# A decoder step on one NeuronCore: experts in two streams over four equal column groups, and attention outputs weighted as they leave the accumulator

## The chip, the cores and the metric

One core of a Trainium2 chip (trn2) runs the whole step. TensorE (PE) multiplies, and writes to the accumulator PSUM (eight banks B[0] to B[7] of 128 partitions x 512 fp32). VectorE (DVE), ScalarE (ACT) and GpSimd (POOL) work elementwise; SyncE (SP) mostly issues transfers. The engines run side by side and wait for one another by semaphores; 16 DMA engines move the data between HBM and SBUF. The metric is the device time of one execution in microseconds.

## The reference

One decoder layer, all in fp32, for 512 prompt tokens and 8 sampled tokens (520 rows, D = 1024). Behind the input projection, one half of the width goes through a linear recurrence, the other through windowed attention of 8 heads; each half is normalized by its root mean square, scaled by its weights, and both are projected:

```python
mix = jnp.concatenate([rms_norm(y_lru, g_lru), rms_norm(y_att, g_attn)], axis=-1) @ w_out
x = layer_norm(DEEPNORM_ALPHA * x + (1.0 + gt1) * mix, ln1_g, ln1_b)
h = x * (1.0 + sc2) + sh2
f = hier_moe(h, w_group, b_group, w_router, b_router, w_gate, w_up, w_down)
```

`hier_moe` takes for each row the best of 4 groups and in it the best two of 8 experts (32 experts, 1024 to 256 and back):

```python
a = jnp.einsum('btd,edf->btef', h, w_gate)
u = jnp.einsum('btd,edf->btef', h, w_up)
z = jax.nn.silu(a) * u * combine[..., None].astype(a.dtype)
return jnp.einsum('btef,efd->btd', z, w_down).astype(h.dtype)
```

The routing of the given inputs follows from the reference. Rows per expert (1040 in all):

```
group 0, experts 0 to 7:    57  29  51  33 137 103 163  91
group 1, experts 8 to 15:    1  25  10  11  20  18   7  14
group 2, experts 16 to 23:   7  20  40  35  39  37  36  14
group 3, experts 24 to 31:   4   7   9   7   1   7   6   1
```

## The kernel before

All engines' programs are written out by hand, each with its own order; semaphores join them. Three stretches matter.

**End of attention.** Four blocks b of 128 tokens. For each, VectorE masks the scores (`mask_rows`), ScalarE takes exponentials (`exps`), VectorE and GpSimd divide; TensorE (`weigh`) transposes the probabilities, ScalarE copies them out (`evacuate_PT`, PT), and TensorE multiplies by the values into B[6]. `store_O` (VectorE, line 1076) copies B[6] to the second half of yT. After the last block ScalarE squares all of that half (line 795), TensorE sums the squares over the partitions (line 1577), VectorE makes mean squares (1114), multiplies the half by g_attn (1116), and takes the reciprocal of the root (1118), which TensorE transposes (1583) before the output projection `project_out`.

**Routing.** VectorE finds the two experts of each row, and from TensorE's counts how many steps each pair of experts needs; each row gets a slot in a table in HBM, written by ten scatters of GpSimd (line 590) and read back as `idx_all`: for each step and partition the row to fetch and the row of y to write.

**Experts.** The 32 experts are 16 pairs. A step takes one pair and up to 64 rows of each of its two experts: rows of the first on partitions 0 to 63, of the second on 64 to 127. By the counts above pairs 2 and 3 need three steps, the others one: 20 steps, in 5 turns of RING = 4 steps, written out four at a time. In a step n

- GpSimd gathers X of step n+3 (`gather`, lines 608 and 610, four buffers), then waits for y of the step and scatters it (`scatter`, 619 and 621);
- TensorE multiplies gate and up (1680: 8 chunks x 2 experts, each in its own 64 columns of the array), transposes the first half of the next X (1661), transposes z (1687), the second half of X, and multiplies down (1699: 2 x 2 x 2);
- ScalarE and VectorE make z, copy the transposes and copy y out (842, 1297, 844, 836, 1289, 849, 1302).

Each expert has 3 parts of 1 MiB (gate, up, down). Three sets of SBUF hold a pair each. SP loads them in the order of the experts (`load_pair`): gate and up when the last gate/up matmul of the pair that holds the set is done (`gu_ps`), down when its last down matmul is (`y_ps`). Every loop runs to a fixed bound (8 turns); turns above the true number are skipped by a branch. Then GpSimd waits for its transfers, marks (648), and SP loads y (`yy`, line 463) for the weighted sum and the last norm.

## Time and profile before

| | |
|---|---|
| time, median of 3 runs | 663.6 us (662.65 to 664.29) |
| the profiled execution | 662.54 us, its span 660.5 us |
| mean granted TensorE clock | 0.92 of full |
| TensorE busy | 539.1 us, 82% of the span |
| VectorE, ScalarE, GpSimd busy | 35%, 24%, 19% |
| chain that ended last | TensorE 63%, VectorE 12%, DMA 9% |
| moved | 168.97 MB, mean 256 GB/s |
| in slices 27 to 36 of 40 | 411 to 421 GB/s, DMA engines busy without a break |

The page divides the span in 40 slices of 16.5 us. Expert work fills slices 21 to 38. TensorE's busy time is a modelled one, since matmuls overlap; where two rows of it meet, the second starts before the first ends, and the distance of the starts is the better measure. Everything in the profile comes from one execution, 2.0 us longer than its span.

### The profile page before, as it was taken

The numbers are of one execution on the slowest core, as the hardware profiler recorded it, in microseconds if no ns is written. First come the engines' busy times: TensorE is split into PE (matmuls) and PEld (weight loads), VectorE is DVE, ScalarE is ACT, GpSimd is POOL, SyncE is SP. The second block draws the span as 40 slices with busy tenths as digits, with TensorE's granted clock in tenths as the row PEclk, the third lists the DMA queues.
The fourth block names the chain that finished last, engine by engine and source line by source line (L and its number), as shares of the span: only waits on it lengthen the run. The fifth ranks groups of instructions, "written<-read, shape, count | busy, mean of one in ns | idle before, by whom it ended". The sixth has DMA issues, their size and how long they took to land.

```text
span 660.5 us, 7214 instructions
## 1 busy us (share of the span) xinstructions
PE 539.1 (82%) x2420; PEld 274.0 (41%) x2421; DVE 229.9 (35%) x524; ACT 159.1 (24%) x332; POOL 124.3 (19%) x186
## 2 busy tenths in 40 slices
PE   1879999999988799961079899989999978789391
PEld 0458777887434344430033334334333323233130
DVE  0331444323394588998011111111111101011178
ACT  1221444525465111220011111111211101011054
POOL 5020010000543440020621121112112111111000
PEclk9969999999799899986579999999999989789795
DMA  8993945401846812119379968249999999996432
GB/s 276 407 363 136 319 163 195 155 4 32 323 171 228 326 46 89 64 36 389 155 261 405 423 251 328 114 188 417 420 418 420 420 419 421 416 411 226 172 130 98
DMA packets 46004, 168.97 MB, mean 256 GB/s; under 512 B 13178, under 2 KB 22450, under 8 KB 30590
## 3 DMA queue, kind: packets, MB, share of 16 engines
q1 hardware_dynamic: 36682, 146.48, 56.6%
q0 software_dynamic: 8944, 21.87, 9.3%
q8 instruction: 27, 0.44, 0.3%
q10 hardware_dynamic: 340, 0.09, 0.1%
q14 instruction: 11, 0.09, 0.0%
HBM read 165.18 MB, written 18.32 MB: 278 GB/s over the span
## 4 chain that ended last, share of the span: by engine, by line
PE 63%; DVE 12%; DMA 9%; SPq 6%; issue 5%; ACT 3%; POOL 1%; POOLq 0%; DVEq 0%
PE B L1680 18%; PE B L1432 16%; PE B L1699 8%; PE B L1596 5%; DMA wex<-in_w_up 4%; PE B L1369 3%; SPq L372 3%; DMA x_tok<-in_x_sample 2%; PE B L1501 2%; SPq L374 1%; SPq L371 1%; PE B L1661 1%; PE B L1687 1%; PE B L1444 1%; PE B L1527 1%
## 5 line engine op out<-in xcount | busy, mean ns | idle before, releaser
L1680 PE MATMUL B<-wex,XT 128*64 128x512 f32 x640 | 149.7, 618 | 19.2 <-DMA wex<-in_w_up 11.2
L1432 PE MATMUL B<-hT,win 128*128 128x256 f32 (+1 forms) x448 | 104.1, 393 | 2.0 <-DVE hT L953 2.0
L1680 PEld LDWEIGHTS B<-wex,XT 128*64 128x64 f32 x640 | 52.9, 142 | 113.8 <-issue 112.0
L1432 PEld LDWEIGHTS B<-hT,win 128*128 128x128 f32 x448 | 86.2, 195 | 22.5 <-issue 9.3
L1699 PE MATMUL B<-wex,zT 128*64 128x512 f32 x320 | 73.1, 598 | 0.6
L1297 DVE TENSOR_TENSOR z<-silu_g,B 128x256 f32<-128x256 f32 x20 | 8.4, 422 | 162.0 <-ACT silu_g L842 162.0
L1661 PE MATMUL B<-ident,X 128*128 128x128 f32 x168 | 28.4, 294 | 26.8 <-DMA X<-h_dram,gidx 26.8
L1596 PE MATMUL B<-wout,yT 128*128 128x512 f32 x112 | 50.1, 605 | 0.0
L842 ACT ACTIVATE silu_g<-B 128x256 f32<-128x256 f32 x20 | 7.7, 386 | 153.5 <-PE B L1680 153.5
L1302 DVE COPY yo<-B 128x512 f32<-128x512 f32 x20 | 13.8, 692 | 83.1 <-PE B L1699 83.1
L619 POOL COPY sidx<-idx_all 128x1 int32 (+1 forms) x20 | 3.6, 182 | 198.8 <-DVE yo L1302 198.8
L1661 PEld LDWEIGHTS B<-ident,X 128*128 128x128 f32 x168 | 22.7, 196 | 43.1 <-issue 43.1
L1699 PEld LDWEIGHTS B<-wex,zT 128*64 128x64 f32 x320 | 21.2, 136 | 38.7 <-issue 34.3
L1596 PEld LDWEIGHTS B<-wout,yT 128*128 128x128 f32 x112 | 21.5, 195 | 26.6 <-issue 26.6
L1722 PE MATMUL B<-yy,wdiag 128*128 128x512 f32 (+1 forms) x40 | 21.5, 699 | 10.2 <-DMA yy<-y_dram 10.0
L610 POOL DMA_INDIRECT X<-h_dram,gidx x23 | 24.1, 1048 | 20.0 <-POOL gidx L608 18.8
L849 ACT ACTIVATE yo<-B 128x512 f32<-128x512 f32 x20 | 12.0, 598 | 62.2 <-PE B L1699 62.2
L565 POOL TENSOR_SCALAR P<-P,rden 128x256 f32<-128x256 f32 (+1 forms) x16 | 14.4, 914 | 59.4 <-DVE rden L1064 59.4
L1369 PE MATMUL B<-ada,cT 128*32 128x512 f32 x160 | 24.0, 704 | 1.7 <-issue 1.0
L621 POOL DMA_INDIRECT y_dram<-yo,sidx x20 | 20.3, 1016 | 17.3 <-POOL sidx L619 17.3
L1289 DVE COPY XT<-B 128x512 f32<-128x512 f32 x21 | 14.4, 684 | 20.3 <-PE B L1661 20.3
L534 POOL DMA_DIRECT2D ada<-in_w_ada x12 | 6.7, 563 | 77.5 <-PE B L1369 77.5
(327 smaller groups left out, 585.0 us busy)
## 6 DMA issues: line engine op xcount, KB each, us to landing
wex<-in_w_gate SPq DMA_DIRECT2D x32, 1024.0 KB, 16.8
wex<-in_w_up SPq DMA_DIRECT2D x32, 1024.0 KB, 19.3
wex<-in_w_down SPq DMA_DIRECT2D x32, 1024.0 KB, 20.4
ada<-in_w_ada POOLq DMA_DIRECT2D x12, 1024.0 KB, 7.4
ada<-in_w_ada SPq DMA_DIRECT2D x8, 1024.0 KB, 8.2
win<-in_w_in SPq DMA_DIRECT2D x7, 1024.0 KB, 14.0
wout<-in_w_out SPq DMA_DIRECT2D x1, 4096.0 KB, 13.1
yy<-y_dram SPq DMA_DIRECT2D x8, 512.0 KB, 6.7
```

The source lines that it names most:

```text
L372: sp.dma_start(to[:, q, KD * DE:GU], u_).then_inc(got, 16)
L565: pool.tensor_scalar(Pm[b % 3][:, h, keys], Pm[b % 3][:, h, keys], rden[:, b % 2, h:h + 1], None, ALU.mult).then_inc(P_ready, 1)
L610: pool.indirect_dma_start(X[:, j, :], None, h_dram[:, :], bass.IndirectOffsetOnAxis(ap=gidx[:, j:j + 1], axis=0), bounds_check=NT - 1, oob ...
L621: pool.indirect_dma_start(y_dram[:, :], bass.IndirectOffsetOnAxis(ap=sidx[:, j:j + 1], axis=0), yo[:, j, :], None, bounds_check=2 * NT - 1 ...
L1289: dve.tensor_copy(XT[:, s % 2, 0:4, :], B[0][:, :].rearrange("p (k m) -> p k m", m=P)).then_inc(XT_v, 1)
L1369: last = pe.matmul(B[7 if r == 2 else 4][32 * g:32 * g + 32, :], cT[:, k, :], w[:, g * 512:(g + 1) * 512], start=(k == 0), stop=(k == KD - 1))
L1432: last = pe.matmul(B[(q % 2) * 2 + h][:, 0:cn], win[:, n % 3, k, col:col + P], hT[:, k, c0:c0 + cn], start=(k == 0), stop=(k == KD - 1))
L1596: last = pe.matmul(B[2 * g + c][:, :], yT[:, FW * g + f, t * P:(t + 1) * P], wout[:, FW * g + f, c * 512:(c + 1) * 512], start=(f == 0), s ...
L1661: last = pe.transpose(B[half][:, (k % 4) * P:(k % 4 + 1) * P], X[:, j, k::KD], ident[:, :])
L1680: last = pe.matmul(B[2 + j % 2][64 * q:64 * q + 64, :], XT[:, j % 2, k, 64 * q:64 * q + 64], gu[:, :, k, :], start=(k == 0), stop=(k == KD ...
L1699: last = pe.matmul(B[5 + c][64 * q:64 * q + 64, :], zT[:, k, 64 * q:64 * q + 64], wex[pl][:, q, dn:dn + 512], start=(k == 0), stop=(k == 1))
L1722: last = pe.matmul(B[2 * (t % 2) + c][0:n, :], wdiag[0:n, t, e, 0:n], yy[0:n, t, e, c * 512:(c + 1) * 512], start=(e == 0), stop=(e == 1))
```

## The change

**Experts.** Group 0's eight experts are now stream A, one expert a step with up to 64 rows; the other 24 are 12 pairs, stream B, with up to 32 rows of each of the two. A step works on both: lanes 0 and 1 of 32 columns for A's rows 0 to 31 and 32 to 63 (the same weights twice), lanes 2 and 3 for B's two experts. By the counts A needs 1 1 1 1 3 2 3 2 = 14 steps, B 1 1 1 1 1 2 2 2 1 1 1 1 = 15, so the loop has 15. A has two buffers of one expert, B two of a pair (as many bytes as before). The loads not made ahead (6 of A, 10 pairs of B) go out in the order in which they are first needed, A first on a tie; VectorE sorts them. X, XT, yo and the bank of gate/up have one buffer each in place of 4, 2, 4 and 2, and the loops go one step a turn, to a bound of 44.

```diff
-CAP = 64
-NPAIR = NE // 2
-MAXSTEP = (2 * NT + (CAP - 1) * NPAIR) // CAP
-RING = 4
+NA, NB = EPG, (NE - EPG) // 2
+WA, WB = 64, 32
+MAXSTEP = max((2 * NT + (WA - 1) * NA) // WA, (2 * NT + (WB - 1) * NB) // WB)
+MINSTEP = max(NA, NB)
+ABUF, BBUF = 2, 2
...
-            sp.wait_ge(lgT_ps, 2)
-            load_expert(2, 1, 0)
+            sp.wait_ge(x1_stored, 16 * (TT + 1))
+            load_b(0, 0)
+            load_b(0, 1)
             sp.wait_ge(lg_ps, 1)
...
-            load_expert(3, 1, 1)
...
+            load_b(1, 0)
+            sp.wait_ge(X_in, 16)
+            load_b(1, 1)
...
+            with sp.Fori(0, LATER) as n:
+                free = sp.value_load(loads_i[0:1, 1, bass.ds(n, 1)], min_val=1, max_val=MAXSTEP)
...
+                for b in range(BBUF):
+                    with sp.If(place == ABUF + b):
+                        sp.wait_ge(gu_ps, free)
+                        for q in range(2):
+                            later_expert(e + q, wB[b][:, q, :], (True, False), wB_in[b])
+                        sp.wait_ge(y_ps, free)
+                        for q in range(2):
+                            later_expert(e + q, wB[b][:, q, :], (False, True), dB_in[b])
...
+            def one(s):
+                pool.wait_ge(XT_ps, counted(2 * s + 2))
+                gather(s + 1, 2 * s + 1)
+                scatter(s)
...
+            with pool.Fori(MINSTEP, MAXSTEP) as s:
+                with pool.If(nsteps > s):
+                    one(s)
```

```diff
+                for a in range(ABUF):
+                    for b in range(BBUF):
+                        with pe.If(arm == BBUF * a + b):
...
                             for k in range(KD):
-                                for q in range(2):
+                                for g, w in enumerate(lanes(a, b)):
...
-                                    last = pe.matmul(B[2 + j % 2][64 * q:64 * q + 64, :], XT[:, j % 2, k, 64 * q:64 * q + 64],
+                                    last = pe.matmul(B[2][32 * g:32 * g + 32, :], XT[:, k, 32 * g:32 * g + 32],
                                                      gu[:, :, k, :], start=(k == 0), stop=(k == KD - 1))
```

**Attention.** `store_O` multiplies by g_attn (gA, its halves set to the partitions of the heads) while it copies. The squares for the norm are taken by ScalarE from the accumulator, unweighted, block by block, into qT; TensorE's transposes of rs stand behind the rest of the first half's projection as before.

```diff
+            def squares(b):
+                act.wait_ge(O_stored, 2 * (b + 1))
+                act.activation(qT[:, :, b * P:(b + 1) * P], B[6][:, :].rearrange("p (g q) -> p g q", q=P), ACT.Square).then_inc(sq_ready, 1)
             for b in range(TT + 1):
                 if b < TT:
                     exps(b)
+                if b >= 2:
+                    squares(b - 2)
                 if b >= 1:
                     evacuate_PT(b - 1)
-            for f in range(FW, 2 * FW):
-                act.activation(sq[:, f, :], yT[:, f, :], ACT.Square).then_inc(sq_ready, 1)
...
-            for f in range(FW, 2 * FW):
-                dve.tensor_scalar(yT[:, f, :], yT[:, f, :], par[:, 32 + f:33 + f], None, ALU.mult).then_inc(yg_ready, 1)
...
-            pe.wait_ge(sO_stored, 2)
+            pe.wait_ge(sO_stored, 4)
```

Where instructions move, first TensorE's program for one expert step (wex_114 is one of the three weight sets, zT the transposed z), before:

```order
L1680 MATMUL B<-wex_114,XT 64x512 [waits w_in0,XT_a,XT_v]
L1680 MATMUL B<-wex_114,XT 64x512 x15
L1661 MATMUL B<-ident,X 128x128 [waits X_in2]
L1661 MATMUL B<-ident,X 128x128 x3
L1687 MATMUL B<-ident,z 128x128 [waits z_ready]
L1687 MATMUL B<-ident,z 128x128
L1661 MATMUL B<-ident,X 128x128 x4
L1699 MATMUL B<-wex_114,zT 64x512 [waits y_a,ada_in0,y_v,zT_ready]
L1699 MATMUL B<-wex_114,zT 64x512 x7
```

and after, the branch for A's first and B's first buffer (wA_114, wB_116):

```order
L1754 MATMUL B<-wA_114,XT 32x512 [waits wA_in0,wB_in0,XT_a,XT_v]
L1754 MATMUL B<-wA_114,XT 32x512
L1754 MATMUL B<-wB_116,XT 32x512 x2
...
L1733 MATMUL B<-ident,X 128x128 [waits X_in]
L1733 MATMUL B<-ident,X 128x128 x3
L1761 MATMUL B<-ident,z 128x128 [waits z_ready]
L1761 MATMUL B<-ident,z 128x128
L1733 MATMUL B<-ident,X 128x128 x4
L1773 MATMUL B<-wA_114,zT 32x512 [waits dA_in0,y_a,dB_in0,y_v,zT_ready]
L1773 MATMUL B<-wA_114,zT 32x512
L1773 MATMUL B<-wB_116,zT 32x512 x2
```

The pieces are 32 and not 64 columns wide and twice as many; the next X has one semaphore, X_in, and the down matmuls wait for the weights of both streams.

GpSimd's start of the expert stage (gidx and sidx are the row numbers of one step), before:

```order
L608 COPY gidx<-idx_all 128x1 [waits idx_in]
L610 DMA X<-h_dram,gidx 128x1024 [waits idx_ready,tab_init]
L608 COPY gidx<-idx_all 128x1
L610 DMA X<-h_dram,gidx 128x1024 [waits idx_ready,tab_init]
...
L619 COPY sidx<-idx_all 128x1 [waits y_a,y_v,tab_init]
L621 DMA y_dram<-yo,sidx 1040x1024 [waits idx_ready,tab_init]
L608 COPY gidx<-idx_all 128x1 [waits XT_ps,tab_init]
L610 DMA X<-h_dram,gidx 128x1024 [waits idx_ready,tab_init]
```

and after, with the turn of the loop behind it:

```order
L640 COPY gidx<-idx_all 128x1 [waits idx_in]
L642 DMA X<-h_dram,gidx 128x1024 [waits idx_ready,tab_init]
L640 COPY gidx<-idx_all 128x1 [waits XT_ps,tab_init]
L642 DMA X<-h_dram,gidx 128x1024 [waits idx_ready,tab_init]
L650 COPY sidx<-idx_all 128x1 [waits y_a,y_v,tab_init]
L652 DMA y_dram<-yo,sidx 1040x1024 [waits idx_ready,tab_init]
...
L640 ISA [waits XT_ps,tab_init]
L640 COPY gidx<-idx_all 128x1
L642 DMA X<-h_dram,gidx 128x1024 [waits idx_ready,tab_init]
L650 ISA [waits y_a,y_v,tab_init]
L650 COPY sidx<-idx_all 128x1
L652 DMA y_dram<-yo,sidx 1040x1024 [waits idx_ready,tab_init]
```

Before (where the pair L608, L610 stands four times in all ahead of L619), three gathers go out ahead of the one that belongs to the loop; now one, and the gather of step n+2 comes behind the scatter of step n.

ScalarE's end of attention (PT: the transposed probabilities, sq: squares), before:

```order
L784 ACTIVATE PT<-B 128x512 [waits O_ps,PT_ps]
L784 ACTIVATE PT<-B 128x512 [waits PT_ps] x3
L795 ACTIVATE sq<-yT 128x520 [waits O_stored,sO_stored]
L795 ACTIVATE sq<-yT 128x520 x3
L797 ACT_TABLE_LOAD
L797 ACTIVATE rs<-rs 128x264 [waits ms_ready]
```

and after:

```order
L814 ACTIVATE qT<-B 128x4x128 [waits O_stored]
L809 ACTIVATE PT<-B 128x512 [waits O_ps,PT_ps]
L809 ACTIVATE PT<-B 128x512 [waits PT_ps] x3
L814 ACTIVATE qT<-B 128x4x128 [waits O_stored]
L825 ACT_TABLE_LOAD
L825 ACTIVATE rs<-rs 128x264 [waits ms_ready]
```

The square of a block now stands ahead of the next block's copies of PT, and waits for VectorE's store.

## Rows read from the trace of the kernel before

**Rows 1.** TensorE's timeline, expert stage: start us, length us, line, operation, tiles, count, [idle before].
```profile
336.50 8.49 PE L1680 MATMUL B<-wex,XT 128*64 128x512 f32 x32 [0.73 <-ACT XT L836]
...
391.61 7.08 PE L1680 MATMUL B<-wex,XT 128*64 128x512 f32 x32
398.62 0.71 PE L1661 MATMUL B<-ident,X 128*128 128x128 f32 x4
399.62 0.51 PE L1687 MATMUL B<-ident,z 128*128 128x128 f32 x2 [0.29 <-DVE z L1297]
...
400.60 3.65 PE L1699 MATMUL B<-wex,zT 128*64 128x512 f32 x16
404.09 7.04 PE L1680 MATMUL B<-wex,XT 128*64 128x512 f32 x32
...
536.61 8.78 PE L1680 MATMUL B<-wex,XT 128*64 128x512 f32 x32 [4.13 <-DMA wex<-in_w_up]
```

**Rows 2.** Three stretches of the expert stage; the last three columns: granted clock, DMA share, GB/s.
```profile
379.00:404.00 25.00, 24.24 (x116) 10.14 (x118) 2.74 (x5) 3.33 (x7) 4.72 (x7) 1.00 0.63 248
481.00:506.00 25.00, 24.16 (x116) 9.83 (x114) 3.43 (x6) 3.94 (x8) 4.89 (x8) 1.00 1.02 420
536.00:553.00 17.00, 14.09 (x60) 5.57 (x62) 1.71 (x3) 1.97 (x4) 1.27 (x3) 0.90 1.02 422
```

**Rows 3.** TensorE's timeline: matmuls of the modulation, 32 stationary columns each.
```profile
28.46 1.92 PE L1369 MATMUL B<-ada_w,cT 128*32 128x512 f32 x16
...
174.06 6.03 PE L1369 MATMUL B<-ada,cT 128*32 128x512 f32 x32 [0.96 <-issue]
```

**Rows 4.** The page's groups: stationary loads of gate/up, xcount | busy us, mean ns | idle before.
```profile
L1680 PEld LDWEIGHTS B<-wex,XT 128*64 128x64 f32 x640 | 52.9, 142 | 113.8 <-issue 112.0
```

**Rows 5.** GpSimd's timeline after the down matmuls of step 1 end (364.44 us).
```profile
365.47 0.18 POOL L619 COPY sidx<-idx_all 128x1 int32<-128x1 int32 x1 [9.87 <-DVE yo L1302]
366.52 1.02 POOL L621 DMA_INDIRECT y_dram<-yo,sidx  x1 [0.87 <-POOL sidx L619]
...
368.59 1.06 POOL L610 DMA_INDIRECT X<-h_dram,gidx  x1 [0.84 <-POOL gidx L608]
```

**Rows 6.** Gathers of X (line 610): all 23, then the one issued at 473.32 us.
```profile
DMA to landing us min/median/max: 3.3/8.7/10.7
...
DMA to landing us min/median/max: 9.4/9.4/9.4
```

**Rows 7.** Timeline of all engines, end of attention and start of the output projection.
```profile
204.05 1.78 DVE L1076 COPY yT<-B 64x256 f32<-64x256 f32 x4 [1.33 <-PE B L1527]
...
204.63 1.09 ACT L784 ACTIVATE PT<-B 128x512 f32<-128x512 f32 x2 [2.70 <-PE B L1518]
...
212.77 2.59 PE L1577 MATMUL B<-sq,ones 128*32 128x264 f32 x32
...
215.76 5.93 DVE L1116 TENSOR_SCALAR yT<-yT,par 128x520 f32<-128x520 f32 x4
...
221.62 1.79 DVE L1118 RECIPROCAL rs<-rs 128x264 f32<-128x264 f32 x1
...
223.46 0.69 PE L1583 MATMUL B<-ident,rs 128*128 128x128 f32 x2 [4.47 <-DVE rs L1118]
```

**Rows 8.** VectorE's timeline, routing ahead of the expert stage.
```profile
310.59 0.17 DVE L1258 TENSOR_SCALAR rank_i<-rank_i 128x10 int32<-128x10 int32 x1
...
311.01 0.17 DVE L1261 SCALAR_TENSOR_TENSOR slot<-rank_i,base_of 128x10 uint32<-128x10 int32 x1
```

**Rows 9.** Timeline of VectorE and GpSimd, end of the expert stage.
```profile
614.41 0.69 DVE L1302 COPY yo<-B 128x512 f32<-128x512 f32 x1 [4.14 <-PE B L1699]
...
616.25 1.93 DVE L1315 TENSOR_SCALAR wdiag<-ident,wt 128x128 f32<-128x128 f32 x10 [1.15 <-issue]
...
616.37 1.04 POOL L621 DMA_INDIRECT y_dram<-yo,sidx  x1 [0.86 <-POOL sidx L619]
...
619.17 0.10 POOL L648 MEMSET mark<- 128x1 f32 x1 [1.76 <-DMA y_dram<-yo,sidx]
```

More of the change, by code:

```diff
@@ L625, in turn @@
-            def turn(i, peeled):
-                for j in range(RING):
-                    s = RING * i + j
-                    if not (peeled and j == 0):
-                        pool.wait_ge(XT_ps, counted(2 * s))
-                    gather((j + AHEAD) % RING, s + AHEAD, AHEAD + 2 * s)
-                    scatter(j, s)
-            for s in range(AHEAD):
-                gather(s, s, s)
-            turn(0, True)
-            with pool.Fori(1, MINTURNS) as i:
-                turn(i, False)
@@ L638, in _ @@
-            pool.wait_ge(steps_ready, 1)
-            nturns = pool.value_load(turns[0:1, 0:1], min_val=MINTURNS, max_val=TURNS)
-            with pool.Fori(MINTURNS, TURNS) as i:
-                with pool.If(nturns > i):
-                    turn(i, False)
-            scattered, gathered = counted(16 * nturns, 16 * nturns + 16)
-            for j in range(RING):
-                pool.wait_ge(y_out[j], scattered)
-                pool.wait_ge(X_in[j], gathered if j < AHEAD else scattered)
-            pool.memset(mark[:, :], 0.0).then_inc(experts_done, 1)
+                pool.tensor_copy(sidx[:, :], idx_all[:, bass.ds(s, 1), 1]).then_inc(idx_ready, 1)
@@ new lines, in scatter @@
+                pool.wait_ge(idx_ready, counted(2 * s + 3))
+                pool.indirect_dma_start(y_dram[:, :], bass.IndirectOffsetOnAxis(ap=sidx[:, :], axis=0),
+                                        yo[:, :], None, bounds_check=2 * NT - 1, oob_is_err=False).then_inc(y_out, 16)
+            def one(s):
+                pool.wait_ge(XT_ps, counted(2 * s + 2))
+                gather(s + 1, 2 * s + 1)
+                scatter(s)
+            gather(0, 0)
+            one(0)
+            with pool.Fori(1, MINSTEP) as s:
+                one(s)
@@ new lines, in _ @@
+            pool.wait_ge(steps_ready, 1)
+            nsteps = pool.value_load(steps_i[0:1, 0:1], min_val=MINSTEP, max_val=MAXSTEP)
+            with pool.Fori(MINSTEP, MAXSTEP) as s:
+                with pool.If(nsteps > s):
+                    one(s)
+            ends = [pool.value_load(ends_i[0:1, j:j + 1], min_val=16 * MINSTEP, max_val=16 * (MAXSTEP + 1)) for j in range(2)]
+            pool.wait_ge(y_out, ends[0])
+            pool.wait_ge(X_in, ends[1])
+            pool.tensor_tensor(mark[:, :], mark[:, :], mark[:, :], ALU.add).then_inc(experts_done, 1)
@@ L860, in row_stats @@
+            copy_XT(0)
+            one(0, True)
+            with act.Fori(1, MINSTEP) as n:
+                one(n, False)
+            nsteps = act.value_load(steps_i[0:1, 0:1], min_val=MINSTEP, max_val=MAXSTEP)
+            with act.Fori(MINSTEP, MAXSTEP) as n:
+                with act.If(nsteps > n):
+                    one(n, False)
             def row_stats(t, n):
@@ L1093, in _ @@
                 if b == 1:
+                    for kv in range(NKV):
+                        for half in range(2):
+                            step(dve.tensor_copy(gA[HD * kv:HD * kv + HD, half::2],
+                                                 par[HD * half:HD * half + HD, 32 + FW + 2 * kv:32 + FW + 2 * kv + 2]))
+                    settle()
                     dve.wait_ge(sO_ps, 1)
@@ L1304, in _, with one @@
-            copy_XT(0, 0)
-            turn(0, True)
-            with dve.Fori(1, MINTURNS) as i:
-                turn(i, False)
-            nturns = dve.value_load(turns[0:1, 0:1], min_val=MINTURNS, max_val=TURNS)
-            with dve.Fori(MINTURNS, TURNS) as i:
-                with dve.If(nturns > i):
-                    turn(i, False)
+                dve.tensor_copy(XT[:, 0:4, :], B[0][:, :].rearrange("p (k m) -> p k m", m=P)).then_inc(XT_v, 1)
+            def one(n, first):
+                dve.wait_ge(silu_done, n + 1)
+                if not first:
+                    dve.wait_ge(zT_ps, n)
+                dve.tensor_tensor(z[:, :], silu_g[:, :], B[2][:, DE:2 * DE], ALU.mult).then_inc(z_ready, 1)
+                copy_XT(n + 1)
+                dve.wait_ge(y_ps, n + 1)
+                if not first:
+                    dve.wait_ge(y_out, 16 * n)
+                dve.tensor_copy(yo[:, 0:512], B[5][:, :]).then_inc(y_v, 1)
@@ L1313, in _ @@
+            copy_XT(0)
+            one(0, True)
+            with dve.Fori(1, MINSTEP) as n:
+                one(n, False)
+            nsteps = dve.value_load(steps_i[0:1, 0:1], min_val=MINSTEP, max_val=MAXSTEP)
+            with dve.Fori(MINSTEP, MAXSTEP) as n:
+                with dve.If(nsteps > n):
+                    one(n, False)
             for t, n in TILES:
```

396 lines of the change are left out of this document (214 added, 182 removed).

## The prediction, made before the run

> **What bounds the kernel now.** I read the page first (TensorE busy 82% of the span, the DMA engines at full share from slice 27 to 36 of 40), then the chain of waits, then TensorE's timeline and the table of stretches. The change lies almost wholly in the expert stage, which runs from the first gate/up matmul at 336.50 to the end of the last down matmuls at 614.4, 277.9 us for 20 steps [rows 1]. A step where nothing is late takes 12.48 us: gate/up 7.01 (391.61 to 398.62), then 1.98 to the down matmuls (transposes of the next X, of z, and 0.29 of waiting for z), down 3.49 (400.60 to 404.09). 20 of these are 249.6 us; the other 28 are a cold first step, stops for instructions and for weights. Two limits lie close together: TensorE's 12.48 per step, and the loads. At full share the DMA engines move 420 GB/s; at 379 to 404 they had only 248 [rows 2], because experts 4 to 7 need three steps per pair, held their weight sets, and SP waited for a free one. At 536.61 TensorE had waited 4.13 us for weights [rows 1]. So fewer steps pay, if loads and rows of X arrive in time.
>
> **Steps.** By the routing counts the loop goes from 20 steps to 15 (A ends 14, B ends 15). Starting the steps of after at 0, A moves to a new expert at steps 1, 2, 3, 4, 7, 9, 12, B to a new pair at 1, 2, 3, 4, 5, 7, 9, 11, 12, 13, 14.
>
> **TensorE's work in a step.** Gate/up was 32 matmul instructions (each fp32 matmul is two) and becomes 64, down 16 and becomes 32, now over four column groups. Two groups: 7.01/32 = 219 ns each [rows 1]. Four groups of 32 columns: the modulation ran 16 in 1.92 us less 0.07 of overlap with the next row, 116 ns each [rows 3]. So gate/up 64 x 0.116 = 7.4, down 3.7: 0.6 more per step, with four pieces in the place of two. The modulation row never ran longer than 16 at full clock, so this is the nearest row and not the thing itself; the upper end is 142 ns, the mean stationary load of a 64-column piece [rows 4], if loads stand in line: 9.1 and 4.5.
>
> **X one step ahead in place of three.** Before, X of step n+3 was gathered during step n. Now there is one X: GpSimd gathers X(n+2) behind the scatter of step n, which waits for y(n). From the end of down(n) GpSimd needs 1.03 us to the copy of sidx, 1.05 to the scatter, 2.07 to the gather: 4.15 us [rows 5]. A gather lands between 3.3 us after its issue (DMA engines idle) and 10.7, median 8.7; the one at 473.32, in full traffic, took 9.4 [rows 6]. I take 3.3 and 9.0. So X(n+2) is there 13.15 us after down(n), but TensorE is through with gate/up(n+1) after 7.4 plus the loop's own time. That was hidden before and now ends each step in which the DMA is busy:
> - long step: 4.15 + 9.0 + 1.6 (transposes) + 3.7 (down) = 18.4.
> - short step (gather on an idle DMA, there after 7.5): 1.5 + 7.4 + 1.6 + 3.7 = 14.2. The 1.5 is my estimate for loop, three value loads and four branches; before, loop turns showed 0.2 to 0.5, behind a half as long dispatch. Between 0 and 2.
>
> **The clock.** After 4.13 us idle the gate/up took 8.78 in place of 7.08 [rows 1]: the granted clock had fallen from 2.4 to 1.2 GHz for part of it, and the stretch has 0.90 [rows 2]; 1.7 us lost. A stop of 1.98 us elsewhere cost nothing. In a long step TensorE idles 13.15 - 8.9 = 4.2 us before 5.3 us of work that ends the step, so I add 1.3: 19.7. The bounds are 0 and 2.4: 32 matmuls of the modulation in a slice where the page has the clock at 0.7 took 6.03 us [rows 3], the down matmuls at that pace 2.3 more than 3.7. The Trainium skill ("TensorE: Matmul & The Clock Gate", section "HAM oscillation — how this bites in real kernels") describes a loop that waits for DMA in each turn and starts each burst cold. Taken whole, that would be 1.7 per long step in place of my 1.3, 4 us more in all.
>
> **Which steps are long.** Left to load in the loop: 26 experts x 3.15 MB = 82 MB, 195 us at 420 GB/s, and 8 MB of rows, 20 us. One expert of A takes 7.5 us, one pair of B 15. Released by the gate/up of steps 0, 1 and 2: 22.5 us each, by step 3 (B5, then A5) 22.5, step 4 15, step 5 none, step 6 22.5, step 7 none, step 8 22.5, step 9 none, steps 10, 11 and 12 15 each. At 19.7 us a step a backlog stands until step 7, so the gathers used in steps 1 to 7 are slow. The one used in step 8 finds an idle DMA, so do those of 10 and 14; 9 and 11 are slow; 12 and 13 meet the tail of a load (about 5.5 and 8.5). Step 0 takes 13.5. Weights themselves are late once, at step 4 by some 2 us, and that lies beside its wait for X. Sum: 13.5 + 9 x 19.7 + 3 x 14.2 + 14.8 + 19.2 = 267.4, against 277.9: **-10.5 us**. With no clock loss the releases move too: about 255; with all unknowns high 274.
>
> **Attention.** Four scalings of 5.93 us leave VectorE between the mean squares and the reciprocal [rows 7]. What is late next is TensorE itself, which runs the rest of the first half's projection until 219.0, where it now waits until 223.46. Against that, ScalarE squares each block ahead of the evacuation of the next probabilities: for the last block it must wait for VectorE's store to end (205.83) and square (0.6), so the evacuation starts at 206.5 and not at 204.63: +1.9; the sample squares delay TensorE 0.45. TensorE then ends the projection at 221.3 and the transposes follow at once: -2.1, and 1.3 of a cold restart is saved. **-3.4**, between 0 and -5. The 16 stores take the same 0.42 us as products; the copies of g_attn lie in a wait of VectorE.
>
> **Routing.** Four more linked small operations of 0.21 (310.59 to 311.01 is two) before slot: **+0.8** [rows 8]. Behind slot about 23 more, with the 900-wide comparison some 12 us: until 324, hidden by the scatter and the first gather, since gate/up starts at 336.50 [rows 1]. The early loads, B0 and half of B1 (9.4 MB from 299), end by 322, ahead of the first gather.
>
> **Leaving the loop.** MAXSTEP goes from 32 to 44, and one turn is now one step: each engine passes 29 empty turns in place of 3. On VectorE 3 empty turns and the exit lay between 614.41 and 616.25 [rows 9], at most 0.6 us each; I take 0.35, as the exit has a part. On GpSimd they stand between the last scatter's issue at 616.4 and the mark that starts the loads of yy: 10.2 us, of which 2.6 lie beside the landing that the mark at 619.17 awaited anyway. **+7.6**, between +1.5 and +12. The other engines have the yy loads as cover.
>
> **Sum.** The profiled execution took 662.5 (span 660.5): 662.5 - 10.5 - 3.4 + 0.8 + 7.6 = 657.0. The median of the runs is 1.1 above it: **658 us**.
>
> **Rivals.**
> - Cheap stops: the idle time costs no clock and empty turns cost 0.1 us. Stage 255, exit +1.5: 663.6 - 23 - 2.6 + 1.5 = 639.5. For it: not every stop before led to a slower gate/up. Against: those above 4 us did.
> - The four groups don't run four deep. At 142 ns a piece, gate/up 9.1, down 4.5: 12 us more, 670. For it, the weight loads, twice as many, pass through one engine; against it the 116 ns. By the Trainium skill ("TensorE: Matmul & The Clock Gate", "Measured speedup vs the span model") three column tiles gave 2.38 and not 3; a like loss on four would be some 135 ns a piece, an estimate, and about 667.
> - **Slower:** every gather meets weights, also those that I call idle, because the loads are spread by the later releases. Then steps 1 to 13 take 19.7, the last 14: 13.5 + 13 x 19.7 + 14.2 = 284, +6, and 663.6 + 6 - 2.6 + 7.6 = 675. The point: with the other terms, the kernel is slower as soon as the mean step is over 18.2 us; my sum has 17.8. For it: 18.4 is already the bare chain with traffic. Against: 195 us of loads can't fill 267.
> - The streams don't balance or the one queue binds: SP waits with A's down part for y and B's load stands behind it. A missed release costs up to 15 us of DMA time in the stage: 673. Also here the case in which the order isn't the sorted one.
>
> **How the numbers follow.** Forecast 0.50 (range 648 to 668), cheap stops 0.18, groups 0.10, every gather 0.17, queue 0.05. This kernel's measurement tells 0.3% (2 us) from no change. Faster than 661.6: 0.36 of the forecast's 0.50 and the cheap stops: 0.54. Within: 0.12. Slower: the rest of the forecast, the groups, the gathers, the queue: 0.34. Range 638 to 676: leaves out a part of the gather case and of the queue.
>
> **What the profile of after would show.** 15 groups of gate/up of some 7.4 us with 64 instructions; the releaser of the transposes of X: the gather, 4 us idle in steps 1 to 7 and less behind; gathers of 9 us beside 3.3; VectorE's scaling gone and TensorE without a stop before the transposes of rs; 8 us more between the last scatter and the mark. Wrong if: TensorE never waits for X (then 640), a step over 18.2 in the mean (then slower), or waits for weights before gate/up above 10 us in all.

## The result: slower, 681.4 us in place of 658

The changed kernel takes 681.37 us (median of 4 runs, 677.91 to 682.05) against 663.6 (median of three runs; a fourth, of 1134 us, is a slow one and counts neither here nor in the ratio); the ratio is 1.0259 (95% interval 1.0213 to 1.0304). The forecast was 658 us with a range of 638 to 676, so both the sign and the range were wrong. The profiled execution took 681.5 us, and the sum had given 657.0 for it: 24.5 us are to be explained.

Lines of the page of the changed kernel (busy time and share of the span; the clock and DMA share of the 40 slices; then groups of instructions):

```profile
span 679.5 us, 8720 instructions
...
PE 489.6 (72%) x2850; PEld 250.4 (37%) x2851; DVE 223.6 (33%) x541; ACT 149.0 (22%) x313; POOL 107.5 (16%) x167
...
PEclk9969999999798999865587887789898988987585
DMA  8992946204719512078679999996969498941332
...
L1754 PE MATMUL B<-wA,XT 128*32 128x512 f32 x480 | 110.7, 615 | 29.3 <-issue 28.6
...
L1733 PE MATMUL B<-ident,X 128*128 128x128 f32 x128 | 29.5, 374 | 81.1 <-DMA X<-h_dram,gidx 81.1
...
L1754 PEld LDWEIGHTS B<-wA,XT 128*32 128x32 f32 x480 | 33.4, 113 | 103.4 <-issue 103.4
```

TensorE is busy for 72% of the span where it was 82%, the clock falls again and again in the expert stage (slices 20 to 37), and 81.1 us of idle time stand ahead of the transposes of X, all of it released by gathers; 27.1 of them lie ahead of the first.

TensorE's timeline where steps 0, 1, 3 and 8 show what they are made of (start, length, line, operation, tiles, count, idle before; A's and B's matmuls alternate, so that each row holds only two; `...` stands for rows left out):

```profile
347.69 0.60 PE L1773 MATMUL B<-wA,zT 128*32 128x512 f32 x2
...
348.12 0.60 PE L1773 MATMUL B<-wA,zT 128*32 128x512 f32 x2
...
360.32 1.07 PE L1754 MATMUL B<-wA,XT 128*32 128x512 f32 x2 [11.59 <-issue]
...
399.74 0.62 PE L1754 MATMUL B<-wA,XT 128*32 128x512 f32 x2 [1.44 <-issue]
...
412.76 1.12 PE L1733 MATMUL B<-ident,X 128*128 128x128 f32 x4 [5.95 <-DMA X<-h_dram,gidx]
413.67 0.63 PE L1761 MATMUL B<-ident,z 128*128 128x128 f32 x2
414.10 1.06 PE L1733 MATMUL B<-ident,X 128*128 128x128 f32 x4
...
505.54 0.71 PE L1733 MATMUL B<-ident,X 128*128 128x128 f32 x4 [0.92 <-DMA X<-h_dram,gidx]
...
506.33 0.61 PE L1733 MATMUL B<-ident,X 128*128 128x128 f32 x4
```

Step 3 waits 5.95 us for X, and what follows runs at the lower clock: four transposes in 1.12 where step 8 has 0.71. Behind step 0 TensorE stands still for 11.59 us and waits for nothing that the profile shows.

All steps by this timeline (us; a step is counted from one end of down to the next, step 0 from its first gate/up):

| step | stop ahead of gate/up | gate/up | wait for X | X to end of down | step |
|---|---|---|---|---|---|
| 0 | | 9.23 | 0 | 5.64 | 14.80 |
| 1 | 11.59 | 9.68 | 0 | 5.64 | 26.85 |
| 2 | 0.61 | 7.07 | 7.45 | 7.59 | 22.72 |
| 3 | 1.44 | 7.07 | 5.95 | 6.81 | 21.27 |
| 4 | 0.68 | 7.07 | 6.36 | 6.59 | 20.70 |
| 5 | 1.72 | 7.07 | 5.29 | 6.50 | 20.58 |
| 6 | 1.39 | 7.07 | 0.56 | 5.07 | 14.09 |
| 7 | 1.70 | 7.07 | 5.58 | 7.79 | 22.14 |
| 8 | 0.47 | 7.07 | 0.92 | 5.07 | 13.53 |
| 9 | 1.14 | 7.07 | 6.44 | 6.88 | 21.53 |
| 10 | 1.31 | 7.07 | 0 | 5.64 | 13.95 |
| 11 | 1.17 | 7.07 | 6.70 | 7.77 | 22.71 |
| 12 | 1.20 | 7.08 | 1.78 | 5.07 | 15.13 |
| 13 | 1.16 | 7.08 | 4.66 | 6.93 | 19.83 |
| 14 | 1.52 | 7.07 | 2.37 | 6.52 | 17.48 |

The stage runs from 333.93 to 621.2, 287.3 us for 15 steps, 19.15 in the mean, where 20 steps had taken 277.9 [rows 1].

GpSimd's timeline between the end of down of step 2 (398.30) and the gather that step 3 awaits, and its landing times (min/median/max of the 16 gathers), the counterparts of [rows 5, 6]:

```profile
399.39 0.18 POOL L650 COPY sidx<-idx_all 128x1 int32 x1 [18.54 <-DVE yo L1371]
400.43 1.01 POOL L652 DMA_INDIRECT y_dram<-yo,sidx  x1 [0.86 <-POOL sidx L650]
401.43 0.21 POOL L640 COPY gidx<-idx_all 128x1 int32 x1
402.47 1.05 POOL L642 DMA_INDIRECT X<-h_dram,gidx  x1 [0.83 <-POOL gidx L640]
...
DMA to landing us min/median/max: 4.1/9.6/10.9
```

4.17 us to the gather, then 10.3 until TensorE starts on X. The gathers that the seven longest of these steps (2 to 5, 7, 9 and 11) wait for land 9.8 to 10.9 us after their issue, 10.3 in the mean.

The stretches of step 3 (long) and step 8 (short); the last three columns are granted clock, DMA share and GB/s:

```profile
398.30:419.60 21.30, 13.89 (x106) 5.40 (x106) 1.80 (x3) 1.96 (x4) 2.44 (x4) 0.84 1.00 412
497.10:510.70 13.60, 12.11 (x106) 4.53 (x106) 1.80 (x3) 1.96 (x4) 2.44 (x4) 1.00 0.58 210
```

The long step has the DMA engines full and a granted clock of 0.84 in the mean; the short one has a DMA share of 0.58 and the clock at 1.00.

The stop behind step 0, in the view of the DMA queues: in each of the stretches 349 to 350, 353 to 354 and 359 to 360 the queue of instructions moves one piece (packets, MB, share), the last one just before gate/up starts at 360.32:

```profile
q8 instruction: 1, 0.02, 6.1%
...
q8 instruction: 1, 0.02, 5.8%
...
q8 instruction: 1, 0.02, 6.0%
```

Behind 362 us that queue moves nothing more, although the steps that follow take all four branches of the loop.

The end of the stage, VectorE and GpSimd, the counterpart of [rows 9]:

```profile
621.41 0.69 DVE L1371 COPY yo<-B 128x512 f32<-128x512 f32 x1 [4.85 <-PE B L1773]
...
637.01 1.92 DVE L1384 TENSOR_SCALAR wdiag<-ident,wt 128x128 f32<-128x128 f32 x10 [14.91 <-issue]
...
623.37 1.01 POOL L652 DMA_INDIRECT y_dram<-yo,sidx  x1 [0.86 <-POOL sidx L650]
637.41 0.20 POOL L673 TENSOR_TENSOR mark<-mark 128x1 f32<-128x1 f32 x1 [13.02 <-issue]
```

From the end of down to the mark 16.2 us pass, where it was 4.8. The chain of waits shows GpSimd's loop in pieces from 623.5 to 635.9: 12.4 us for 29 empty turns, 0.43 each.

The attention part, the counterpart of [rows 7]:

```profile
205.82 0.60 ACT L814 ACTIVATE qT<-B 128x512 f32<-128x512 f32 x1 [3.93 <-DVE yT L1103]
206.31 1.08 ACT L809 ACTIVATE PT<-B 128x512 f32<-128x512 f32 x2
...
218.93 1.80 DVE L1155 RECIPROCAL rs<-rs 128x264 f32<-128x264 f32 x1 [0.49 <-ACT rs L825]
...
221.41 0.38 PE L1696 MATMUL B<-ident,rs 128*128 128x128 f32 x2
```

The square waits for VectorE's store and the evacuation starts at 206.31 (forecast 206.5); TensorE transposes rs at 221.41 (forecast 221.3), without a stop.

### The profile page after: what moved, and what is told of

It is laid out like the page before. It is cut to its first block, busy times and chain, and to the rows that moved or that the text cites. A ratio compares the mean times of both kernels' runs of the same rounds, so it can differ in the third digit from the quotient of the medians.

```text
span 679.5 us, 8720 instructions
## 1 busy us (share of the span) xinstructions
PE 489.6 (72%) x2850; PEld 250.4 (37%) x2851; DVE 223.6 (33%) x541; ACT 149.0 (22%) x313; POOL 107.5 (16%) x167
## 4 chain that ended last, share of the span: by engine, by line
PE 49%; DMA 21%; issue 11%; DVE 11%; ACT 3%; POOL 2%; POOLq 2%; SPq 1%; DVEq 0%
DMA X<-h_dram,gidx 16%; PE B L1501 15%; PE B L1773 9%; PE B L1663 5%; DMA ada_m<-in_w_ada 4%; PE B L1754 4%; PE B L1733 4%; PE B L1438 2%; PE B L1570 2%; DVE yo L1371 1%; PE B L1513 1%; PE B L1632 1%; PE B L1793 1%; PE B L1597 1%; POOL table L622 1%
## 5 line engine op out<-in xcount | busy, mean ns | idle before, releaser
L1754 PE MATMUL B<-wA,XT 128*32 128x512 f32 x480 | 110.7, 615 | 29.3 <-issue 28.6
L1754 PE MATMUL B<-wB,XT 128*32 128x512 f32 x480 | 110.7, 615 | 0.0
L1733 PE MATMUL B<-ident,X 128*128 128x128 f32 x128 | 29.5, 374 | 81.1 <-DMA X<-h_dram,gidx 81.1
L1754 PEld LDWEIGHTS B<-wA,XT 128*32 128x32 f32 x480 | 33.4, 113 | 103.4 <-issue 103.4
L1773 PE MATMUL B<-wA,zT 128*32 128x512 f32 x240 | 64.1, 683 | 0.2
L1773 PE MATMUL B<-wB,zT 128*32 128x512 f32 x240 | 64.1, 683 | 0.0
L1793 PE MATMUL B<-yy,wdiag 128*128 128x512 f32 (+1 forms) x40 | 21.5, 699 | 21.7 <-DMA yy<-y_dram 21.5
L1360 DVE COPY XT<-B 128x512 f32<-128x512 f32 x16 | 11.1, 691 | 71.9 <-PE B L1733 71.9
L1371 DVE COPY yo<-B 128x512 f32<-128x512 f32 x15 | 10.4, 692 | 72.2 <-PE B L1773 72.2
L1773 PEld LDWEIGHTS B<-wA,zT 128*32 128x32 f32 x240 | 14.3, 125 | 39.5 <-issue 35.2
L1754 PEld LDWEIGHTS B<-wB,XT 128*32 128x32 f32 x480 | 27.4, 113 | 0.0
L596 POOL TENSOR_SCALAR P<-P,rden 128x256 f32<-128x256 f32 (+1 forms) x16 | 14.5, 918 | 59.7 <-DVE rden L1091 59.7
L876 ACT ACTIVATE yo<-B 128x512 f32<-128x512 f32 x15 | 9.0, 597 | 56.5 <-PE B L1773 56.5
## 6 DMA issues: line engine op xcount, KB each, us to landing
wB<-in_w_up SPq DMA_DIRECT2D x24, 1024.0 KB, 11.1
```

The lines of the kernel that those rows point to most:

```text
L596: pool.tensor_scalar(Pm[b % 3][:, h, keys], Pm[b % 3][:, h, keys], rden[:, b % 2, h:h + 1], None, ALU.mult).then_inc(P_ready, 1)
L876: act.activation(yo[:, 512:D], B[6][:, :], ACT.Copy).then_inc(y_a, 1)
L1360: dve.tensor_copy(XT[:, 0:4, :], B[0][:, :].rearrange("p (k m) -> p k m", m=P)).then_inc(XT_v, 1)
L1371: dve.tensor_copy(yo[:, 0:512], B[5][:, :]).then_inc(y_v, 1)
L1733: last = pe.transpose(B[half][:, (k % 4) * P:(k % 4 + 1) * P], X[:, k::KD], ident[:, :])
L1754: last = pe.matmul(B[2][32 * g:32 * g + 32, :], XT[:, k, 32 * g:32 * g + 32], gu[:, :, k, :], start=(k == 0), stop=(k == KD - 1))
```

## Experiments

Ten kernels. The theory after the result: the long steps are the chain of down, copy of y, scatter, gather and landing, with the lowered clock behind it; the stop behind step 0 is TensorE's own code being fetched; the end is empty turns. The main rival: the loads set the pace, and the gathers are late beside them.

**The gather ahead of the scatter.**

```diff
             def one(s):
-                pool.wait_ge(XT_ps, counted(2 * s + 2))
-                gather(s + 1, 2 * s + 1)
+                pool.wait_ge(XT_ps, counted(2 * s + 4))
+                gather(s + 2, 2 * s + 2)
                 scatter(s)
 
             gather(0, 0)
+            pool.wait_ge(XT_ps, counted(2))
+            gather(1, 1)
```

> The changed kernel, but GpSimd issues the gather of X(n+2) ahead of the scatter of step n, as soon as TensorE has transposed X(n+1), in place of behind it. One more column in the table. Theory (the chain down, copy of y, scatter, gather, landing ends the long steps): the gather goes out about 3.6 us (down) + 4.2 us (rows 5) earlier, so the waits of TensorE for X, 54 us in 12 steps behind the first, fall under 12 us, and a long step from 21.4 us to 15. Loads then bind in part: 82 MB of weights and 8 MB of rows from 343 us at 420 GB/s end at 558, and two steps follow. Total 640 us, between 632 and 650. Rival (the loads set the pace, X is late only beside them): the waits for X turn into waits for weights, the stage stays within 10 us of 287, total 672 to 681.

Measured: 641.01 us (640.73 to 642.54), ratio to the kernel before 0.9644 (0.9619 to 0.9669). TensorE's waits from 330 to 590 (engine, line, releaser: us in total, times, longest), and the stretch from 375 to 560:

```profile
PE B L1735 <- DMA X<-h_dram,gidx: 26.9, 1, 26.9
PE B L1756 <- issue: 25.9, 10, 12.7
PE B L1756 <- DMA wB<-in_w_up: 23.1, 5, 11.0
375.00:560.00 185.00, 150.71 (x1255) 54.73 (x1248) 20.12 (x36) 22.54 (x46) 28.48 (x47) 0.94 1.00 411
```

Only the first gather is still waited for. The theory holds: one exchange of two calls gives 40 us, and the changed kernel passes from slower to faster than before. The 23.1 us of weights (steps 3, 4 and 14 above all) are the second limit, with the DMA share at 1.00.

**The loops ended at 16 turns.**

```diff
-            with pool.Fori(MINSTEP, MAXSTEP) as s:
+            with pool.Fori(MINSTEP, 16) as s:
```

and the same on ScalarE, VectorE and TensorE.

> The changed kernel with the loops of TensorE, VectorE, ScalarE and GpSimd ended after 16 turns in place of 44. It leaves out 28 turns that are empty with these inputs; nothing else. Theory (29 empty turns at 0.43 us on GpSimd stand between the last scatter and the mark): the 16.2 us from the end of the last down matmul to the mark become 4.8 as before, total 681.4 - 11.4 = 670. Rival (the mark waits for the last scatter in heavy traffic, or the yy loads are slow by themselves): under 3 us.

Measured: 673.18 us (671.37 to 674.15). From the end of down (623.97) to the mark it takes 5.1 us, and the mark waits for the scatter again:

```profile
626.09 1.15 POOL L652 DMA_INDIRECT y_dram<-yo,sidx  x1 [0.86 <-POOL sidx L650]
629.05 0.19 POOL L673 TENSOR_TENSOR mark<-mark 128x1 f32<-128x1 f32 x1 [1.82 <-DMA y_dram<-yo,sidx]
```

28 of the 29 empty turns are gone, and with them 11.1 us. The time fell by less (the median by 8.2, the profiled execution by 8.9, the forecast was 11.4), because the steps of this execution ended 2.7 us later.

**The later loads almost empty.**

```diff
-                    sp.dma_start(to[:, 0:KD * DE], g).then_inc(got, 16)
+                    sp.dma_start(to[:, 0:16], g[:, 0:16]).then_inc(got, 16)
```

and the same for up and down.

> The changed kernel, but each later load of weights brings 16 columns of the 2048 of its part (64 B in place of 8 KB a partition); the expert outputs are computed with stale weights. Same instructions, waits and gathers, without the traffic. Theory: gathers land in 3.3 to 4.5 us, the waits of TensorE for X vanish, each step takes 13.8 to 14.2, and no slow transposes follow. The stop of 11.6 us ahead of step 1's gate/up was three pieces of code fetched one after the other behind the weights (349, 353, 359 us): it falls to some 4 us. Stage 14.8 + 4 + 14 x 13.9 = 213, total 607. Rival for the stop (step 1 waits for the second half of pair 1, loaded early): it stays at 11.6.

Measured: 621.09 us in one run, 14 more than forecast. The long steps behind the loads are gone (steps 2 to 5 take 13.85, 16.50, 13.69 and 14.28), and the gathers land in less than half the time. The stage is 228.5 us and not 213: the stop behind step 0 is 4.3 us longer than forecast, step 3 has a slow gate/up (8.78), and step 14 takes 19.19, since it still waits 3.85 us for X. Its gather lands after 8.4 us beside a load that was not made light, 2 MB of x_tok for the last norm. But the stop behind step 0 is still there:

```profile
DMA to landing us min/median/max: 3.0/4.3/9.3
356.76 1.07 PE L1754 MATMUL B<-wA,XT 128*32 128x512 f32 x2 [8.34 <-issue]
```

Here the three pieces come at 345 to 348, 348 to 351 and 351 to 355. So the stop is 8.3 us beside nearly idle DMA engines (share 0.04 from 346 to 351 us, 0.47 in the next 5) and 11.6 in traffic (0.93): my 4 was half of it, and that there are three in a row matters more than what they share the DMA with. The rival (the stop waits for the early loads of pair 1) had it unchanged at 11.6 and speaks against itself, though 3.3 us are not much; the code walk below decides.

**The attention part alone, on the kernel before.** The edit is the second diff of the change, without the first.

> The kernel before with the attention part of the change alone: g_attn in the store, squares from the accumulator, no scalings, transposes of rs behind the projection. Theory as predicted: -3.4 us, 0 to -5; TensorE's transposes of rs at 221.4 us in place of 223.5, so 660.2. Rival: expert loads are tied to other marks and the stage's end stays, since the first loads start no earlier: 0.

Measured: 660.04 us (658.62 to 661.26) against 664.74 beside it, ratio 0.9935 (0.9913 to 0.9957): -4.3 us, at the far end of the expected range. It carries through to the end.

**TensorE kept busy while it waits for X.**

```diff
+                            for _ in range(12):
+                                pe.matmul(B[3][:, :], ident[:, :], XT[:, 0:4, :], start=True, stop=True)
                             pe.wait_ge(X_in, 16 * n + 32)
```

> The changed kernel with 12 matmuls of ident by XT into an unused bank (24 instructions, some 5.3 us at full clock) between gate/up and the wait for the next X, in each step. They add work and nothing to the result. Theory (the long steps pay the halved clock on top of the wait): X lands when it did, the 8 long waits of 4.7 to 7.5 us shrink to 2 or less, the clock stays at 1.00, and the transposes and down behind them take 5.2 us as in short steps in place of 6.8 to 7.8: a long step falls from 21.4 to 19.7 us. Short steps grow by up to 5.3 us, so the total rises by some 10 us. Rival (the clock falls for another reason than the idle time): transposes and down stay at 7 to 8 us in the long steps.

Measured: 766.35 us in one run. The 24 filling instructions took 10.6 us and not 5.3: I had given each the 219 ns of an instruction that runs beside another column group, and alone it takes 433 (10.40 us from its first row to the next one's start). So X is never late behind step 0, every step is some 24 us long, and the total rose by 85 us in place of 10. The mechanism is shown all the same; transposes behind 10.6 us of work, then the first gate/up of step 1, then the stretch of step 2:

```profile
352.33 0.61 PE L1733 MATMUL B<-ident,X 128*128 128x128 f32 x4
...
374.83 1.07 PE L1754 MATMUL B<-wA,XT 128*32 128x512 f32 x2 [17.54 <-issue]
...
399.00:423.00 24.00, 22.33 (x130) 9.08 (x130) 2.33 (x4) 2.37 (x5) 2.64 (x5) 1.00 0.94 371
```

Clock 1.00, and 4.96 us from the transposes to the end of down in all 15 steps, where the seven longest of the changed kernel have 7.13 in the mean: the lowered clock costs 2.2 us in a long step. A second thing came with it: 24 more instructions in each of the four branches made the stop behind step 0 17.5 us. Four pieces come between 355 and 375, three of them in the stop and one just ahead of it.

**The loop begun one turn earlier.** TensorE passes all four branches while it waits for the first gather; the first transposes stand in a fifth.

```diff
+                with pe.If(arm == ABUF * BBUF):
+                    pe.wait_ge(X_in, 16)
+                    transpose_X(0)
+                    transpose_X(1)
 
             pe.wait_ge(steps_ready, 1)
-            pe.wait_ge(X_in, 16)
-            transpose_X(0)
-            transpose_X(1)
...
-            with pe.Fori(0, MAXSTEP) as n:
-                with pe.If(nsteps > n):
+            with pe.Fori(0, MAXSTEP + 1) as n:
+                with pe.If(nsteps >= n):
```

> The changed kernel, but TensorE's loop begins one turn earlier, with a fifth branch that holds the first transposes of X: it passes the four branches and their tests while it still waits for the first gather. Theory (the stops ahead of steps 0 and 1, 2.2 and 11.6 us, are TensorE's own code, three pieces of 16 KB fetched at 349, 353 and 359 us): the stop ahead of step 1 falls to one piece, some 4 us or less, the one ahead of step 0 to under 1; total 681.4 - 9 = 672. Rival (the pieces are the matmuls of the fourth branch itself, or do not stay): the stop remains above 8 us, total 678 to 682.

Measured: 677.49 us (676.64 to 679.24), where 672 was forecast. Four pieces now come between 315 and 330, none behind 334, and the stops ahead of steps 0 and 1 fall from 2.2 and 11.6 to 1.35 and 2.4. TensorE's waits from 330 to 620:

```profile
PE B L1734 <- DMA X<-h_dram,gidx: 77.6, 14, 28.4
PE B L1755 <- issue: 15.8, 11, 2.4
PE B L1755 <- DMA wB<-in_w_up: 9.8, 3, 4.7
```

That the stop ahead of step 1 was code is settled: only TensorE's entry into its loop was moved, and the stop went with the pieces. For the time it counts little: 3.9 us. Without the stop step 1 waits for X and takes 19.76 us, and of the 10 us that step 5 is earlier (450.4 for 460.9) only 3 are left at the end of the stage (618.3 for 621.2). Ahead of steps 3, 4 and 5 TensorE now waits for weights, and step 6 meets traffic and waits 5.5 us for X, where it waited 0.6.

**The kernel before with rows one step ahead.**

```diff
-AHEAD = RING - 1
+AHEAD = 1
```

> The kernel before with rows gathered one step ahead in place of three (AHEAD = 1, the four buffers remain): X(n+2) goes out behind the scatter of step n, as in the changed kernel; two streams, columns, weights and the code are untouched. Theory (the depth of the gathers is what costs): a step of 12.5 us grows to 4.2 + 10.8 + 2.3 + 4.5 = 21.5 with weights on the move and to 13.5 without; with 13 of 20 steps in traffic +100 us, between +70 and +120, so 735 to 785. Rival (two streams with twice the weights per step are what makes gathers slow): gathers land in 5 us and the loss is under 40 us.

Measured: 724.80 us (720.91 to 728.71), ratio 1.0896 (1.0838 to 1.0954). The waits for X over the whole execution (the first, 26.6, was there before):

```profile
PE B L1661 <- DMA X<-h_dram,gidx: 100.8, 20, 26.6
```

74 us of waits behind the first, and 61.6 us more in the time. That is below my range of 70 to 120: 13 steps do wait above 3 us for X, as I had counted, but they take 19.4 us in the mean and not 21.5. It is above the rival's 40, and the gathers land in 6.4 us (median), up to 11.0: the depth of the gathers costs this in the old scheme too, so the two streams are not needed for it. One other thing moved with the constant: an early load of weights that waited for the third gather now waits for the first.

**The three mends together.** Gather first, the loop one turn earlier, the loops to 16.

> The gather ahead of the scatter, the earlier first turn of TensorE's loop and the loops ended at 16 turns (28 empty turns left out), together. If the three are separate as I hold: 641.0 - 9 to 11 (exit) - 5 to 9 (walk, which also releases the third loads earlier) = 622 to 627, ahead of both kernels. If the loads bind: the walk gives nothing here, 631.

Measured: 626.87 us (626.50 to 628.37), ratio 0.9447 (0.9411 to 0.9483): 37 us less than the kernel before. TensorE's waits from 330 to 580, and the stretch from 345 to 560, of the combined version:

```profile
PE B L1757 <- DMA wB<-in_w_up: 27.6, 4, 14.2
PE B L1757 <- issue: 17.1, 10, 2.4
345.00:560.00 215.00, 167.81 (x1386) 61.14 (x1382) 22.27 (x39) 25.70 (x53) 31.48 (x52) 0.92 1.00 409
```

The same stretch in the changed kernel:

```profile
345.00:560.00 215.00, 146.82 (x1157) 54.65 (x1156) 18.99 (x32) 21.24 (x44) 26.86 (x44) 0.87 0.89 357
```

357 GB/s have become 409, and the DMA engines are never idle. The exit gives its 11 us in full (down ends at 577.4, the mark stands at 582.5), the walk only 4.5 of its 10: the stage takes 243.6 us against 248.1 with the gather alone.

**The pair ahead of the expert on a tie.**

```diff
-                                   ... (P, LATER_A, LATER_B)), ALU.is_lt))
+                                   ... (P, LATER_A, LATER_B)), ALU.is_le))
```

> The combined version (gather first, earlier first turn, loops to 16) with one comparison in the sort changed, so that on a tie stream B's pair is loaded ahead of stream A's expert (is_le in place of is_lt). The pair was the one TensorE waited for, 14.2 and 10.8 us ahead of steps 3 and 4, and it stood in SP's queue behind the wait for y of the down part of A. Theory (queue order matters): these waits fall by 5 us or more, 626.9 becomes 621. Rival (the DMA engines run at 420 GB/s without a break from 345 to 560 us, so the order only moves the wait): 625 to 629.

Measured: 633.02 us (631.59 to 635.83), slower by 6 than the combined version. Waits from 330 to 585:

```profile
PE B L1757 <- DMA wA<-in_w_up: 31.6, 4, 12.2
...
PE B L1757 <- DMA wB<-in_w_up: 2.0, 1, 2.0
```

The wait has only changed its stream, and grown from 27.6 to 33.6. Both theories miss; the order as the change has it is the better one.

**The combined version with almost empty later loads.**

> The combined version with the later loads cut to 16 of 2048 columns as in the run with light loads; expert outputs use stale weights. It shows what is left when neither rows nor weights come late. Theory: all 15 steps at 13.7 to 14.2 us, stage 14.8 + 14 x 13.9 = 209, so 34 below the 243.5 us of the combined version, total 593. Rival (something else than the loads stretches the steps): above 600.

Measured: 601.35 us in one run, 8 more than the theory's 593 and just above the rival's 600; the stretch of the stage, and TensorE's stops in it:

```profile
335.00:552.00 217.00, 189.37 (x1590) 69.53 (x1589) 25.03 (x44) 29.34 (x60) 35.88 (x59) 0.97 0.21 69
PE B L1757 <- issue: 22.6, 14, 2.4
```

The stage takes 217.7 us, 26 less than with the loads. It is not 209: the stops ahead of gate/up, 1.6 us in the mean, are larger than I took them (some 5 us in all), and behind two of them, 2.33 and 2.36 us long, gate/up took 8.77 and 8.72 in place of 7.07 (3.4 us). So something else than the loads does stretch the steps, as the rival had it, but it is TensorE's own loop: what is left is 15 steps of 14.5 us.

## Why the prediction was wrong

The 24.5 us, step by step of the sum:

| term of the prediction | predicted | measured | difference |
|---|---|---|---|
| start of gate/up (attention, routing) | 333.9 | 333.93 | 0 |
| step 0 | 13.5 | 14.8 | +1.3 |
| step 1 | 19.7 | 26.85 | +7.2 |
| long steps 2, 3, 4, 5, 7, 9, 11 | 7 x 19.7 = 137.9 | 151.65 | +13.8 |
| step 6 | 19.7 | 14.1 | -5.6 |
| steps 8, 10, 14 | 42.6 | 45.0 | +2.4 |
| steps 12, 13 | 34.0 | 35.0 | +1.0 |
| end of the stage to the end | 55.7 | 60.3 | +4.6 |

- **The mechanism was right, and its price too low.** That X comes one step ahead is what makes the long steps: shown by the exchange of the gather and by the kernel before with one step ahead. The step of the prediction that failed is the term "long step", 19.7 us where seven have 21.66. From the end of down to X I took 4.15 + 9.0; the seven have 14.53 in the mean, since the landing took 10.3 and not 9.0, above the 9.4 that [rows 6] has for a gather in full traffic. That is the larger part, 1.3 us a step. From X to the end of down I took 1.6 + 3.7 + 1.3; they have 7.13. The clock's part, by the run that kept TensorE busy, is 2.2 and not 1.3, while the bare work is 4.96 and not 5.3. Where I took a middle value between 0 and 2.4, the row at the lower clock [rows 3] was the nearer one, and the trace of before had two more rows that I did not use, a loss of 2.2 us behind a longer stop and of 1.7 behind a shorter one:

```profile
570.40 9.29 PE L1680 MATMUL B<-wex,XT 128*64 128x512 f32 x32 [4.81 <-DMA wex<-in_w_up]
...
587.57 8.78 PE L1680 MATMUL B<-wex,XT 128*64 128x512 f32 x32 [2.32 <-issue]
```

The Trainium skill's picture ("TensorE: Matmul & The Clock Gate", "HAM oscillation — how this bites in real kernels"), a loop that waits for DMA and starts each burst cold, is what the trace shows in the long steps, at 2.2 us a step.
- **The stop behind step 0 was missed altogether.** It makes step 1 7.2 us longer than forecast; taking it away gave 3.9 us of the whole (the code walk). I gave the loop 1.5 us a step and looked for code only in VectorE's and GpSimd's turns. TensorE's loop now has four branches, and at step 1 it takes the fourth for the first time. Three pieces come one after the other, 11.6 us. The rows of before had stops for instructions and I named them, but gave them no term in after. The Trainium skill ("Runtime: NRT & Kernel Launch", section "Instruction fetch mechanics") says that a taken branch beyond the pages at hand must fetch its target first; the trace and the code walk agree, and I hadn't weighed it. Its sentence that only two pages are held does not fit: four pieces come from 336 to 360 us, and behind 362 us the steps take all four branches and no piece is fetched.
- **Which steps are long** was right for 12 of 15: 8 and 10 short, 2 to 5, 7, 9 and 11 long, 12 and 13 between, and step 0 as it was. Step 1 is long by the stop, behind which its X had long landed. Step 6 was short; in the code walk, where the stop behind step 0 is gone, it is long (20.95), so the stop had shifted the loads' backlog. Step 14 was half long: its gather, issued at 607.93, meets the 2 MB of x_tok that SP issues at 604.62, lands after 6.7 us where I had an idle DMA, and X is waited for 2.37 us.
- **The exit.** The mechanism held and the size was off: 0.43 us per empty turn on GpSimd for my 0.35, 11.4 us for 7.6, near my upper end of 12. From the mark to the end 0.7 us more pass than before, which no run here explains.
- **TensorE's work** came out below the forecast: gate/up 7.07 for 7.4, down 3.64 for 3.7. That is as fast as the 7.01 of the two 64-column pieces. The rival of four groups that don't run four deep is dead, and with it the loss that the Trainium skill's figure for three column tiles ("TensorE: Matmul & The Clock Gate", "Measured speedup vs the span model") would have given: 64 instructions in 7.07 us are 110 ns each, half of the 219 before.
- **Attention and routing** held as mechanisms, and first gate/up at 333.93 for 333.9 is luck in part. There are three parts in it that I had as two: attention alone -4.3 for -3.4 (a run), routing +0.2 for +0.8 (5.24 us from the start of the last operation ahead of the wait for TensorE's counts to that of slot, for 5.03), and a stop ahead of step 0 that is 1.4 us longer (2.18 for 0.73). No piece of code is fetched in that stop; in the code walk, where the loop is entered earlier, it is 1.35.
- **The rivals.** The one on the slower side, every gather meets weights, gave 675 with all steps at 19.7; the time came near it, but not its reason, since steps 6, 8 and 10 met an idle DMA. The point that I gave, a mean step of 18.2, did decide: it is 19.15. The cheap stops are refuted by the 2.2 us and the 0.43 us, and the queue of loads did not bind here: TensorE waits for weights ahead of gate/up only once, 0.68 us at step 4. It does bind once the gathers are early. My chance of 0.34 for slower was too low because three of the terms (the exit, the clock and the landing) were put lower than the nearest rows, and the one for code was missing. These four errors had the same sign. My reading that only stops above 4 us had cost clock was wrong as well, as the row at 587.57 shows.

One reading of the page was off by one, and no term rests on it: the DMA engines are full in slices 28 to 36, and slice 27 has 188 GB/s.

What stays open: by how much the backlog of the loads, shifted by the stop, lengthened the gathers of steps 9 to 14 in the changed kernel. No run here holds the one fixed while it moves the other.

## What to carry to other kernels

When a change gives up a ring of buffers for a simpler loop, write out the chain from the last use of the buffer to the landing of its next content, with landings as they are in full traffic, and count what the engine loses when it starts again: here 14.5 + 7.1 us, where a step of before took 12.5. Then look whether the order of two calls on the issuing queue can take half of that chain away before giving up the scheme: here it was worth 40 us of 681. Code has its price as well: the first passage through a branch, and each empty turn of a loop to a fixed bound, hardly show in the rows of the kernel before (it had 3 empty turns and not 29) and need a term of their own.
